# A two-layer hybrid diffusion step: shift and scale applied to token rows, squares on ScalarE, the router with tokens moving, sixteen ring slots for the experts

## The chip, the core and the metric

The kernel runs on one core of one Trainium2 chip. It is written as five programs, one for each engine: TensorE (PE) for matrix products and turns (transposes), VectorE (DVE), ScalarE (ACT), GpSimd (POOL) and SyncE (SP), which issues nearly all DMA transfers of weights. Semaphores join them. The metric is the device time of one execution in microseconds (us). The kernel before takes 3149.83 us, the median of three runs from 3146.45 to 3152.2.

## The reference, cut to what matters

640 tokens of 1024 elements (512 latent, 128 context) go through two layers and a final norm, all in float32:

```
mod = silu(c) @ w_mod[l] + b_mod[l]        # one row of 6*1024 for each group of tokens
shift1, scale1, gate1, shift2, scale2, gate2 = split(mod, 6)
h = rms_norm(x, g_norm1) * (1 + scale1) + shift1
x = x + gate1 * token_mixing(h, ...)       # w_in, four attentions, w_gate, w_branch, w_out
h = rms_norm(x, g_norm2) * (1 + scale2) + shift2
aff = softmax(h @ w_router)                # 16 experts
gate, idx = top_k(aff.T, cap)              # per expert: 64 latent and 16 context tokens
y[e] = (silu(h[idx[e]] @ w_g[e]) * (h[idx[e]] @ w_u[e])) @ w_d[e]
x = x + gate2 * scatter_add(gate * y)
```

The caches of the latent tokens and the keys and values that are also returned belong to the attentions, which the change does not touch but for where some buffers lie.

## The kernel before, in words

**Stages.** First comes the modulation: `w_mod` of both layers in 96 chunks of 512 KB. Then for each layer: first norm; 96 chunks of dense weights (w_in, gates, branches, attentions between them, w_out); second norm and router; 16 experts of 24 chunks each (w_e_gate, w_e_up and w_e_down, 4 MB apiece, 8 chunks apiece). A chunk is 128 partitions x 1024 floats. The experts of a layer are a hardware loop of seven turns with two experts in each, and two more experts behind it.

**The path of a chunk.** SP fills slot g modulo 8 of `ring` once TensorE has used up the chunk that lay there (`ring_used`; L514 in the modulation, L507 dense, L573 experts). ScalarE copies the chunk to one of four `high` slots as float32r, a shortened float32 (`split_high`, L1013). VectorE subtracts that copy from the chunk and puts the difference, `low`, in place of the ring slot (L1290 in line, L1724 in the experts); of every four chunks of the experts GpSimd splits one (L1893). TensorE then makes three products for each product of the reference: high by high, low by high, high by low (`three`, L445 to L447). Tokens are split the same way. A slot of `ring` is held from the start of its load to the last product on it, a slot of `high` from the copy on.

**The norm.** For a tile of 128 tokens VectorE sums squares (L1374), ScalarE takes the root (L1053), VectorE multiplies the tokens by the reciprocal (L1388) into `xn`, TensorE turns them into eight blocks of 128 channels in PSUM (L610), and ScalarE multiplies and adds there, in place, since now a partition is a channel: 4 instructions of 128 columns per half (`modulate`, L1063), with (1 + scale) times the gain in `amod` and the shift in `modcol`. ScalarE's copy (L1016) and VectorE's difference (L1295) give `hT_high` and `hT_low`, the turned tokens. For `amod` and `modcol` the modulation's rows of shift and scale are turned into columns by TensorE (L642); every third row, a gate, stays a row and is stored in device memory by a DMA that ScalarE issues (`mod_dram`).

**Router.** The turned tokens of a tile are the stationary operand (128 columns), and 16 columns of `w_router` move past them: 24 products per tile (L445 to L447). Softmax and top-k follow on VectorE and ScalarE (L1224 is the load of the exponent's table there).

**Experts' rows.** `xn` of the second norm, before shift and scale, lies in device memory (`xn_out`). GpSimd gathers 80 rows of an expert by an indirect DMA (L1886), TensorE turns them (L939), VectorE applies scale and shift in PSUM with four instructions per half (`rows_mod`, L1674 to L1677), then ScalarE splits high, VectorE low. The result of an expert leaves through VectorE (`y_half`, L1688) and an indirect DMA of GpSimd that adds 80 rows to the residual (L1908, the scatter); the residual is loaded again as the next layer's tokens or for the final norm (L1385).

**Order.** Each engine works its list strictly as written. The lists follow the chunks: at chunk g ScalarE copies chunk g + 4, VectorE or GpSimd subtracts chunk g + 4, and between chunks stand the token steps. In the experts `rows_mod` of the next expert stands at chunk 3 and its low part at chunk 5.

Of the kernel before, what the change touches and what calls it, by code (L numbers as in the profile page):

```python
# [7 lines left out]
F32 = mybir.dt.float32  # L8
# [9 lines left out]
T = (NS + NP) // P  # L18
# [16 lines left out]
HIGH = 4  # L35
N_MOD = 6 * D // NW
# [194 lines left out]
MOD_COLS = [sum(1 for r in range(q) if r % 3 < 2) for q in range(6 * L + 1)]  # L231
LOW_POOL = [sum(map(by_pool, range(g + 1))) for g in range(N_CHUNKS + HIGH)]
LOW_DVE = [g + 1 - LOW_POOL[g] for g in range(N_CHUNKS + HIGH)]


def hybrid_step(nc, x_prompt, x_sample, cache_diff_k, cache_diff_v, cache_na_k, cache_na_v, cache_swa_k,
# [7 lines left out]
    with ctx:  # L244
# [21 lines left out]
        hT = [sb("hT_high", [P, KD, T * P], F32R), sb("hT_low", [P, KD, T * P], F32R)]  # L266
        att_at = nc.sbuf_base
        att = sb("att", [P, 9952])
        U_at = nc.sbuf_base
# [32 lines left out]
        vmla = M[:, 1280:2816].rearrange("p (k n) -> p k n", k=6)  # L302
        ckvT = M[:, 2816:3584]
        cqT = M[:, 3584:4864].rearrange("p (k n) -> p k n", k=2)
        kvn_b = M[:, 4864:4992]
        merged = rows(M, 0, D)
        gate2_b = M[:, 3584:4608]
        gfin_b = M[:, 2560:3584]
# [4 lines left out]
        rtmp = oTr[:, 512:768]  # L313
        ybuf = oTr[:, 0:2048].rearrange("p (b n) -> p b n", b=2)
# [25 lines left out]
        modcol = sb("modcol", [P, L * 6 * KD * 2])  # L340
        amod = sb("amod", [P, L * 2 * KD * 2])
        gn_col = sb("gn_col", [P, L * 2, KD])
# [5 lines left out]
        modsum = U[0:2, 4096:5120]  # L348
        pair_sum = sb("pair_sum", [4, 2])
        st = sb("st", [P, 160])  # L350
        ss, var, sd, rstd = st[:, 0:5], st[:, 5:10], st[:, 10:15], st[:, 15:20]
# [19 lines left out]
        ring_full = [sem(f"ring_full{i}") for i in range(RING)]  # L371
# [5 lines left out]
        mod_row, mod_tr, mod_col = sem("mod_row"), sem("mod_tr"), sem("mod_col")  # L377
        mod_sum, mod_out = sem("mod_sum"), sem("mod_out")
        sum_ready = sem("sum_ready")
        amod_ready = sem("amod_ready")  # L380
        x_in = [sem(f"x_in{i}") for i in range(T)]
        mod_done = sem("mod_done")
        var_ready, sd_ready, xn_ready = sem("var_ready"), sem("sd_ready"), sem("xn_ready")
# [23 lines left out]
        gate1_in, gate2_in, gfin_in = sem("gate1_in"), sem("gate2_in"), sem("gfin_in")  # L407
# [70 lines left out]
        def gain_col(l, w, k, m):  # L478

            a = ((l * 2 + w) * KD + k) * 2 + (1 if m < TS else 0)  # L480
            return amod[:, a:a + 1]
# [1511 lines left out]
```

## Time and profile before

| | |
|---|---|
| median of three runs | 3149.83 us (3146.45 to 3152.2) |
| profiled execution | 3149.15 us, span 3147.3 us |
| TensorE busy | 2746.4 us (87%) |
| VectorE busy | 1984.2 us (63%) |
| ScalarE busy | 1599.6 us (51%) |
| GpSimd busy | 862.2 us (27%) |
| DMA | 587.46 MB, mean 187 GB/s |
| mean granted TensorE clock | 0.951 |

Busy time is the union of an engine's instructions over the whole span. The DMA share is the mean busy share of the core's 16 DMA engines. It is 0.9 or more in the modulation and in both stretches of experts, and far lower in the attentions between, so the mean of 187 GB/s says little of a single stage.

### The profile page before, as it was taken

The numbers are of one execution on the slowest core, as the hardware profiler recorded it, in microseconds if no ns is written. First come the engines' busy times: TensorE is split into PE (matmuls) and PEld (weight loads), VectorE is DVE, ScalarE is ACT, GpSimd is POOL, SyncE is SP. The second block draws the span as 40 slices with busy tenths as digits, with TensorE's granted clock in tenths as the row PEclk, the third lists the DMA queues.
The fourth block names the chain that finished last, engine by engine and source line by source line (L and its number), as shares of the span: only waits on it lengthen the run. The fifth ranks groups of instructions, "written<-read, shape, count | busy, mean of one in ns | idle before, by whom it ended". The sixth has DMA issues, their size and how long they took to land.

```text
span 3147.3 us, 41275 instructions
## 1 busy us (share of the span) xinstructions
PE 2746.4 (87%) x13702; PEld 1965.2 (62%) x13702; DVE 1984.2 (63%) x3185; ACT 1599.6 (51%) x2382; POOL 862.2 (27%) x513
## 2 busy tenths in 40 slices
PE   6869999999985988998979999998998689898984
PEld 2357777777774555555548777776777455555552
DVE  7853366435355888888865346644435788888885
ACT  5644444334233666666654444434324466666663
POOL 0003000311301444444441100111121254444443
PEclk9989999999996999999989999999997799999997
DMA  9932111211332999999982201211123599999996
GB/s 325 328 116 69 45 35 34 74 34 61 120 126 101 322 329 329 332 328 326 328 309 69 70 31 34 66 43 61 63 97 121 201 334 328 333 329 331 332 332 221
DMA packets 193419, 587.46 MB, mean 187 GB/s; under 512 B 26888, under 2 KB 36934, under 8 KB 193286
## 3 DMA queue, kind: packets, MB, share of 16 engines
q1 hardware_dynamic: 176886, 529.77, 48.1%
q0 software_dynamic: 16336, 55.81, 6.1%
q8 instruction: 80, 1.31, 0.2%
q14 instruction: 53, 0.43, 0.0%
q10 hardware_dynamic: 64, 0.13, 0.0%
HBM read 560.47 MB, written 25.16 MB: 186 GB/s over the span
## 4 chain that ended last, share of the span: by engine, by line
PE 56%; DVE 16%; issue 10%; DMA 8%; ACT 7%; POOL 1%; SPq 1%; ACTq 0%; DVEq 0%; POOLq 0%
PE bank L445 15%; PE bank L447 14%; PE bank L446 14%; DMA ring<-in_w_e_up 7%; DVE low L1724 4%; PE bank L835 4%; ACT high L1013 4%; PE bank L807 4%; DVE low L1290 3%; PE bank L825 2%; ACT bank L1063 1%; DVE xeT_low L1295 1%; DVE att L1374 1%; POOL low L1893 1%; DVE st L1551 1%
## 5 line engine op out<-in xcount | busy, mean ns | idle before, releaser
L1013 ACT ACTIVATE high<-ring 128x1024 fp32r<-128x1024 f32 (+1 forms) x1012 | 1047.4, 1050 | 538.2 <-PE bank L447 370.8
L1724 DVE TENSOR_TENSOR low<-ring,high 128x1024 fp32r<-128x1024 f32 (+1 forms) x564 | 836.6, 1515 | 233.1 <-ACT high L1013 232.4
L1893 POOL TENSOR_TENSOR low<-ring,high 128x1024 fp32r<-128x1024 f32 (+1 forms) x194 | 510.6, 2632 | 693.7 <-ACT high L1013 693.7
L445 PE MATMUL bank<-high,hT_high 128*128 128x512 f32 (+2 forms) x1280 | 517.0, 404 | 30.6 <-ACT sigr L1086 13.7
L445 PE MATMUL bank<-high,xeT_high 128*80 128x512 f32 x1024 | 422.3, 412 | 109.8 <-DVE xeT_low L1295 62.2
L447 PE MATMUL bank<-high,hT_low 128*128 128x512 f32 (+2 forms) x1280 | 483.6, 378 | 0.0
L446 PE MATMUL bank<-low,hT_high 128*128 128x512 f32 (+2 forms) x1280 | 482.1, 377 | 0.0
L446 PE MATMUL bank<-low,xeT_high 128*80 128x512 f32 x1024 | 411.8, 402 | 0.0
L447 PE MATMUL bank<-high,xeT_low 128*80 128x512 f32 x1024 | 411.4, 402 | 0.0
L1290 DVE TENSOR_TENSOR low<-ring,high 128x1024 fp32r<-128x1024 f32 (+2 forms) x254 | 302.1, 1221 | 112.7 <-ACT high L1013 111.1
L1184 ACT ACTIVATE att<-bank,st 128x640 f32<-128x640 f32 (+3 forms) x200 | 136.5, 683 | 348.3 <-DVE st L1556 253.6
L445 PEld LDWEIGHTS bank<-high,xeT_high 128*80 128x80 f32 x1024 | 155.4, 152 | 236.8 <-issue 72.8
L445 PEld LDWEIGHTS bank<-high,hT_high 128*128 128x128 f32 x1280 | 243.1, 190 | 82.7 <-ACT sigr L1086 18.3
L447 PEld LDWEIGHTS bank<-high,hT_low 128*128 128x128 f32 x1280 | 242.2, 189 | 44.6
L446 PEld LDWEIGHTS bank<-low,hT_high 128*128 128x128 f32 x1280 | 243.3, 190 | 32.0
L445 PE MATMUL bank<-high,hidT_high 128*80 128x512 f32 x512 | 204.6, 400 | 17.9 <-DVE hidT_low L1295 15.9
L1863 POOL TENSOR_TENSOR M<-M,sigr 128x512 f32<-128x512 f32 x60 | 102.6, 1729 | 416.9 <-DVE sigr L1481 416.9
L447 PEld LDWEIGHTS bank<-high,xeT_low 128*80 128x80 f32 x1024 | 155.8, 152 | 88.4 <-issue 7.6
L1551 DVE TENSOR_REDUCE st<-bank 128x1 f32<-128x640 f32 (+3 forms) x200 | 136.6, 683 | 113.4 <-PE bank L807 111.2
L446 PE MATMUL bank<-low,hidT_high 128*80 128x512 f32 x512 | 202.8, 396 | 0.0
L447 PE MATMUL bank<-high,hidT_low 128*80 128x512 f32 x512 | 201.6, 394 | 0.0
L446 PEld LDWEIGHTS bank<-low,xeT_high 128*80 128x80 f32 x1024 | 156.3, 153 | 71.7 <-issue 6.0
(240 smaller groups left out, 3503.8 us busy)
## 6 DMA issues: line engine op xcount, KB each, us to landing
ring<-in_w_e_down SPq DMA_DIRECT2D x260, 512.0 KB, 4.7
ring<-in_w_e_gate SPq DMA_DIRECT2D x256, 512.0 KB, 6.0
ring<-in_w_e_up SPq DMA_DIRECT2D x256, 512.0 KB, 7.2
ring<-in_w_mod SPq DMA_DIRECT2D x96, 512.0 KB, 6.0
ring<-in_w_gate SPq DMA_DIRECT2D x64, 512.0 KB, 3.8
ring<-in_w_in SPq DMA_DIRECT2D x24, 512.0 KB, 4.8
ring<-in_w_branch SPq DMA_DIRECT2D x16, 512.0 KB, 4.2
ring<-in_w_out SPq DMA_DIRECT2D x16, 512.0 KB, 4.7
```

Of the source, the lines that this page charges most:

```text
L445: nc.tensor.matmul(out, lhs[0], rhs_high, start=start, stop=False)
L446: nc.tensor.matmul(out, lhs[0], rhs_low, start=False, stop=False)
L447: return nc.tensor.matmul(out, lhs[1], rhs_high, start=False, stop=stop)
L807: ins = mm(ps[p % 2][:, col:col + w], qT[r0:r0 + rn, b, un["m"] * P:(un["m"] + 1) * P], kT[r0:r0 + rn, b, a:a + w], start=True, stop=True)
L835: ins = mm(bank(6, P, P + HD), probT[:, ui % 2, i * P:(i + 1) * P], v_src(un, kb), start=(i == 0), stop=(i == len(un["kb"]) - 1))
L1013: A(high[:, g % HIGH, :, 0:w], ring[:, g % RING, :, 0:w], ACT.Copy).then_inc(high_done, 1)
L1184: A(prob[:, p % 4, 0:w], ps[p % 2][:, 0:w], ACT.Exp, bias=negm[:, p % 8:p % 8 + 1], scale=SCALE[un["br"]], accum_out=sm[:, p % 8:p % 8 + 1 ...
L1290: V.tensor_tensor(low[:, g % RING, :, 0:w], ring[:, g % RING, :, 0:w], high[:, g % HIGH, :, 0:w].bitcast(F32), ALU.subtract).then_inc(low_ ...
L1551: then(V.tensor_reduce(mx[:, c8:c8 + 1], S[:, 0:w], AX.X, ALU.max))
L1724: V.tensor_tensor(low[:, (g + HIGH) % RING, :, 0:w], ring[:, (g + HIGH) % RING, :, 0:w], high[:, g % HIGH, :, 0:w].bitcast(F32), ALU.subtr ...
L1863: G.tensor_tensor(dst, dst, sig[:, m, :], ALU.add).then_inc(g_add, 1)
L1893: G.tensor_tensor(low[:, g % RING, :, 0:w], ring[:, g % RING, :, 0:w], high[:, g % HIGH, :, 0:w].bitcast(F32), ALU.subtract).then_inc(low_ ...
```

## The change

Five things change together.

1. **Ring.** In the experts `ring` has 16 slots and `high` 8. Eight of the slots are the old ring, the other eight lie in `att`, which the attentions use: five at its start, and three where `xn` (two tiles) and `sq` of the norm stand (`SLOT_E` gives the order; `plan_ring` works out which chunk a slot waits for). Of the `high` slots four are the old ones and four lie on `hT_high`. ScalarE, VectorE and GpSimd split eight chunks ahead instead of four. The first five loads into new slots wait for the last evacuation of the attention (`o_ev`), three more for the turns and the stores of the second norm. Dense weights keep 8 and 4.
2. **Shift and scale.** All 12 modulation rows stay rows: none is turned, each is copied to `modsum` (two slots) and stored, and rows of scale become (1 + scale) x gain on the way. GpSimd loads gain and shift, copied to all 128 partitions, and VectorE applies them to token rows ahead of the turn: one pass with reciprocal and gain, one that adds the shift. `modulate`, `rows_mod`, `modcol`, `amod` and the four column loads of the gains go; the stored `xn` that the experts gather is now shifted and scaled.
3. **Squares.** The sum of squares is a ScalarE instruction with an accumulator, followed by the root there.
4. **Router.** 16 columns of `w_router` are the stationary operand and 128 tokens move; the 16 x 128 logits are copied by ScalarE and turned back by TensorE, tile by tile, between the turns of the norm.
5. **Order.** The low parts of the second norm stand two tiles behind instead of one. GpSimd loads the first layer's tokens without waiting for the stored modulation rows, and the last four loads of the ring, which nothing used, go.

```diff
+RING_E = 16
+HIGH_E = 8
+SLOT_E = [8, 9, 10, 11, 12, 0, 1, 2, 3, 4, 5, 6, 7, 13, 14, 15]
...
+        a, h = (SLOT_E[e % RING_E], e % HIGH_E) if e >= 0 else (g % RING, g % HIGH)
...
-        ring = sb("ring", [P, RING, KC, NW])
-        low = over("low", [P, RING, KC, NW], ring_at, 0)
-        high = sb("high", [P, HIGH, KC, NW], F32R)
+        sb("ring_mem", [P, RING * KC * NW])
         att_at = nc.sbuf_base
         att = sb("att", [P, 9952])
+        ring = nc.alloc_sbuf_tensor_at("ring", [P, RING_E, KC, NW], F32, offset=(ring_at + 31) // 32 * 32)
+        low = over("low", [P, RING_E, KC, NW], ring_at, 0)
+        high = over("high", [P, HIGH_E, KC, NW], high_at, 0)
...
# SP, experts
-                        sp.wait_ge(ring_used, i * (2 * CH_EXP) + (g + k - RING + 1))
+                        if i is not None:
+                            sp.wait_ge(ring_used, i * (2 * CH_EXP) + SLOT_FREE[g + k])
+                        elif SLOT_FREE[g + k] is not None:
+                            sp.wait_ge(ring_used, SLOT_FREE[g + k])
+                        if i is None and g == g0 and k == 0:
+                            sp.wait_ge(o_ev, N_UNIT * (l + 1))
+                        if i is None and SLOT[g + k] == 13:
+                            sp.wait_ge(norm_tr, 2 * T * (2 * l + 2))
+                            for b in range(2):
+                                sp.wait_ge(xn_out[b], xn_store(l, 4 - b))
...
# PE, router
                 for m in range(T):
+                    pe.wait_ge(norm_low, 2 * (T * q2 + m + 1))
+                    for k in range(KD):
+                        ins = three(bank(6 + m % 2, 0, P)[0:NE, :], [t[:, k, :] for t in w_r2], hT[0][:, k, m * P:(m + 1) * P],
+                                    hT[1][:, k, m * P:(m + 1) * P], k == 0, k == KD - 1)
+                    ins.then_inc(lgT_full, 1)
                     if m + 3 < T:
                         norm_turn(q2, m + 3, 0)
-                    pe.wait_ge(norm_low, 2 * (T * q2 + m + 1))
-                    for k in range(KD):
-                        ins = three(bank(6, NE * m, NE * (m + 1)), [t[:, k, m * P:(m + 1) * P] for t in hT],
-                                    w_r2[0][:, k, :], w_r2[1][:, k, :], k == 0, k == KD - 1)
+                    if m:
+                        turn_logits(m - 1)
...
# ACT, modulation: every row is stored
+                if q >= 2:
+                    mod_store(q - 2)
...
-                if q >= 3 and q % 3 == 0:
-                    act.wait_ge(sum_ready, q // 3)
-                    act.dma_start(mod_dram[(q - 1) // 6][:, ...], modsum).then_inc(mod_out, 16)
...
# ACT, norm
+                    A(sq, xt_of(q)[:, m, :], ACT.Square, accum_out=ss[:, m:m + 1]).then_inc(sq_done, 1)
+                    act.wait_ge(sq_done, t + 1)
+                    A(sd[:, m:m + 1], ss[:, m:m + 1], ACT.Sqrt, bias=eps, scale=1.0 / D).then_inc(sd_ready, 1)
...
# DVE, norm
-                then(V.tensor_tensor_reduce(sq, xt[:, m, :], xt[:, m, :], 1.0, 0.0, ALU.mult, ALU.add, ss[:, m:m + 1]))
...
-                    V.tensor_scalar(xn[:, m % 2, :], xt[:, m, :], rstd[:, m:m + 1], None, ALU.mult).then_inc(xn_ready, 1)
+                    then(V.scalar_tensor_tensor(out=xn[:, m % 2, :], in0=xt[:, m, :], scalar=rstd[:, m:m + 1], in1=gain_b[q % 2][:, g, :],
+                                                op0=ALU.mult, op1=ALU.mult))
+                    V.tensor_tensor(xn[:, m % 2, :], xn[:, m % 2, :], shift_b[q % 2][:, g, :], ALU.add).then_inc(xn_ready, 1)
...
# POOL: gain and shift of a norm, for each group of tokens
+            def mod_in(q, g):
+                l, w = divmod(q, 2)
+                for dst, i in ((gain_b[w], 3 * w + 1), (shift_b[w], 3 * w)):
+                    pool.dma_start(dst[:, g, :], mod_dram[l, g:g + 1, i * D:(i + 1) * D].broadcast_to([P, D])).then_inc(gain_in[1 - g], 16)
```

**SP, from the last dense weights to the first expert.** The kernel before:

```order
L507 DMA ring<-in_w_out 128x2x512 [waits ring_used] x8
L573 DMA ring<-in_w_e_gate 128x1024 [waits ring_used] x8
L584 UNCONDITIONAL_BRANCH
L584 ISA
L573 ISA [waits ring_used]
L573 DMA ring<-in_w_e_up 128x1024
```

The same place in the changed kernel:

```order
L525 DMA ring<-in_w_out 128x2x512 [waits ring_used] x8
L599 DMA ring<-in_w_e_gate 128x1024 [waits o_ev]
L599 DMA ring<-in_w_e_gate 128x1024 x4
L599 DMA ring<-in_w_e_gate 128x1024 [waits ring_used] x3
L599 DMA ring<-in_w_e_up 128x1024 [waits ring_used] x5
L599 DMA ring<-in_w_e_up 128x1024 [waits xn_out1,xn_out0,norm_tr]
L599 DMA ring<-in_w_e_up 128x1024 x2
L612 UNCONDITIONAL_BRANCH
```

Before, eight chunks are issued ahead of the loop, each behind a slot that the dense weights free; now sixteen are, five of them behind the end of the attention and three behind the second norm's stores.

**VectorE, between top-k and the loop of the experts.** `idx_g` holds the list for the gather. The kernel before:

```order
L1655 COPY idx_g<-idxT 80x1
L1674 TENSOR_TENSOR bank<-bank,amod 128x4x64 [waits xe_tr]
L1675 TENSOR_TENSOR bank<-bank,amod 128x4x16
L1676 TENSOR_TENSOR bank<-bank,modcol 128x4x64 [waits exp_step]
L1677 TENSOR_TENSOR bank<-bank,modcol 128x4x16
...
L1295 TENSOR_TENSOR xeT_low<-bank,xeT_high 128x320 [waits xe_high] x2
L1290 TENSOR_TENSOR low<-ring,high 128x1024 [waits high_done] x6
```

The changed kernel:

```order
L1702 COPY idx_g<-idxT 80x1
L1344 TENSOR_TENSOR low<-ring,high 128x1024 [waits high_done] x3
L1349 TENSOR_TENSOR xeT_low<-bank,xeT_high 128x320 [waits xe_high] x2
L1344 TENSOR_TENSOR low<-ring,high 128x1024 [waits high_done] x6
L1762 UNCONDITIONAL_BRANCH
```

The eight instructions of shift and scale (the second four are left out above) are gone, and three splits of chunks 5 to 8 stand ahead of the rows' own.

**ScalarE, second norm and router.** `st` holds the sums, roots and reciprocals. The kernel before, from the last split of the dense weights' stage on:

```order
L1013 ACTIVATE high<-ring 128x1024 [waits ring_used,ring_full7]
L1053 ACT_TABLE_LOAD
L1053 ACTIVATE st<-st 128x1 [waits var_ready] x2
L1063 ACTIVATE bank<-bank,modcol,amod 128x128 [waits norm_tr]
L1063 ACTIVATE bank<-bank,modcol,amod 128x128 x3
L1016 ACTIVATE hT_high<-bank 128x4x128 [waits mod_done]
```

The changed kernel, at the end of the same stretch:

```order
L1039 ACTIVATE hT_high<-bank 128x4x128 [waits norm_tr] x4
L1257 ACTIVATE sigr<-bank 16x128 [waits lgT_full]
L1039 ACTIVATE hT_high<-bank 128x4x128 [waits norm_tr] x2
L1257 ACTIVATE sigr<-bank 16x128 [waits lgT_full] x4
L1036 ACTIVATE high<-ring 128x1024 [waits ring_used,ring_full8]
L1036 ACTIVATE high<-ring 128x1024 [waits ring_used,ring_full9]
L1036 ACTIVATE high<-ring 128x1024 [waits ring_used,ring_full10]
L1036 ACTIVATE high<-ring 128x1024 [waits ring_used,ring_full11]
L1273 ACT_TABLE_LOAD
L1273 ACTIVATE lg<-lg 128x80 [waits lg_sub]
```

The products and sums in PSUM are gone from ScalarE; five copies of logits have come, and behind them, ahead of the exponent, the copies of the experts' first four chunks.

## Rows read from the trace of the kernel before

**Rows 1.** Busy time by stretch; columns: busy us per engine, clock, DMA share, GB/s.

```profile
997.00:1641.00 644.00, 579.50 (x2552) 360.44 (x2552) 518.10 (x579) 437.81 (x479) 306.51 (x124) 0.97 0.94 327
...
2467.00:3107.00 640.00, 575.07 (x2548) 358.55 (x2546) 518.65 (x579) 439.65 (x480) 309.66 (x125) 0.98 0.93 326
```

**Rows 2.** DMA view of 1100 to 1600 us: speed in 40 slices, one issue.

```profile
GB/s 321 310 346 353 287 334 374 271 315 379 313 303 375 306 329 368 331 307 353 329 299 331 380 282 320 375 309 301 371 312 301 373 312 327 350 344 287 322 385 292
...
x_resid<-oTr,idx_s POOLq DMA_INDIRECT x12, 8.1
```

**Rows 3.** Busy time by stretches of 8 us in the experts, columns as above.

```profile
1008.00:1016.00 8.00, 8.00 (x43) 5.25 (x41) 5.03 (x5) 7.32 (x9) 2.86 (x2) 1.00 1.00 369
...
3084.00:3092.00 8.00, 5.33 (x27) 3.11 (x25) 6.42 (x7) 4.76 (x6) 3.09 (x2) 1.00 1.03 350
...
1224.00:1232.00 8.00, 6.59 (x22) 4.12 (x23) 8.00 (x11) 4.70 (x6) 2.50 (x1) 0.79 0.85 312
```

**Rows 4.** Chain of waits, 1200 to 1245 us: start, us, what.

```profile
1206.05 0.24 PE bank L447
...
1206.31 7.58 DMA ring<-in_w_e_up
```

**Rows 5.** Timeline of PE, one expert: start, us, instruction, idle before and releaser.

```profile
1216.27 0.46 PE L445 MATMUL bank<-high,xeT_high 128*80 128x512 f32 x1 [1.18 <-POOL low L1893]
...
1225.41 0.46 PE L445 MATMUL bank<-high,xeT_high 128*80 128x512 f32 x1 [1.91 <-DVE xeT_low L1295]
...
1239.38 0.46 PE L445 MATMUL bank<-high,hidT_high 128*80 128x512 f32 x1 [0.58 <-DVE hidT_low L1295]
```

**Rows 6.** DMA view of 0 to 150 us: speed in 40 slices.

```profile
GB/s 20 13 352 394 415 413 409 411 407 306 321 332 357 405 375 367 328 362 309 220 311 342 356 390 368 365 304 358 310 246 297 271 331 368 395 275 359 397 293 298
```

**Rows 7.** Timelines of DVE, PE and ACT, second norm and router, layer 0.

```profile
929.28 0.68 DVE L1604 TENSOR_TENSOR att<-bank,U 128x512 f32<-128x512 f32 x1
...
937.02 0.68 DVE L1604 TENSOR_TENSOR att<-bank,U 128x512 f32<-128x512 f32 x1
...
948.13 0.69 DVE L1295 TENSOR_TENSOR hT_low<-bank,hT_high 128x512 fp32r<-128x512 f32 x1 [1.31 <-ACT hT_high L1016]
...
963.44 0.24 DVE L1631 TENSOR_REDUCE lgs<-bank 128x5 f32<-128x80 f32 x1 [10.87 <-PE bank L447]
...
942.78 0.36 PE L445 MATMUL bank<-w_r_high,hT_high 128*128 128x16 f32 x1
...
963.04 0.36 PE L447 MATMUL bank<-w_r_high,hT_low 128*128 128x16 f32 x1
...
951.90 1.28 ACT L1224 ACT_TABLE_LOAD   x1
```

**Rows 8.** Costliest groups of the page, and timeline of DVE at the end.

```profile
L1290 DVE TENSOR_TENSOR low<-ring,high 128x1024 fp32r<-128x1024 f32 (+2 forms) x254 | 302.1, 1221 | 112.7 <-ACT high L1013 111.1
...
3136.18 1.28 DVE L1385 SCALAR_TENSOR_TENSOR att<-att,st,M 128x1024 f32<-128x1024 f32 x1
```

**Rows 9.** Timeline of DVE before the first expert of layer 0.

```profile
993.81 0.43 DVE L1674 TENSOR_TENSOR bank<-bank,amod 128x256 f32<-128x256 f32 x1 [5.80 <-PE bank L939]
...
995.94 1.09 DVE L1295 TENSOR_TENSOR xeT_low<-bank,xeT_high 128x320 fp32r<-128x320 f32 x2
```

**Rows 10.** Timelines of ACT and SP in the modulation stage.

```profile
91.52 8.02 ACT L1013 ACTIVATE high<-ring 128x1024 fp32r<-128x1024 f32 x8 [2.82 <-DVE U L1333]
...
105.01 3.90 ACT L1013 ACTIVATE high<-ring 128x1024 fp32r<-128x1024 f32 x4 [5.47 <-DVE U L1347]
...
2.31 2.96 SPq L498 DMA_DIRECT2D gn_col<-in_g_norm  x4
```

**Rows 11.** Timelines of DVE and PE at the entry of layer 0.

```profile
172.01 1.27 DVE L1333 TENSOR_TENSOR U<-bank,U 4x512 f32<-4x512 f32 x2
...
194.27 0.46 PE L445 MATMUL bank<-high,hT_high 128*128 128x416 f32 x1 [2.00 <-DVE hT_low L1295]
```

**Rows 12.** Timeline of POOL after the last expert.

```profile
3114.89 0.64 POOL L1930 DMA_DIRECT2D M<-in_g_final  x1 [4.38 <-DMA x_resid<-oTr,idx_s]
```

More of the change, by code:

```diff
@@ L370, in hybrid_step @@
         const_in = sem("const_in")
-        ring_full = [sem(f"ring_full{i}") for i in range(RING)]
+        ring_full = [sem(f"ring_full{i}") for i in range(RING_E)]
         ring_used = sem("ring_used")
@@ L1109, in ct_out @@
                     ins.then_inc(ct_ev, 1)
[L1112 removed]
+                rms(q1, 0)
                 for m in range(T):
                     if m + 1 < T:
[L1115 to L1116 removed]
+                        rms(q1, m + 1)
+                    norm_highs(q1, m)
+                    if l == 0 and m == 0:
+                        for b in range(2):
+                            act.wait_ge(mod_out[b], 16 * 3 * L)
                     if m:
@@ L1244, in expert @@
                         g = g0 + CH_GATE0 + e * CH_EXP + j
-                        if j == 4 and not last:
+                        if j == 2 and not last:
                             rows_high(1 - e, n_exp * 2 + 2)
@@ L1253, in expert @@
                                 high_part(hidT[0][:, 4 * half:4 * half + 4, :], bank(6 + half, 0, 4 * CAP), hidT_high)
-                        split_high(g + HIGH, i, NEXT_W if last and l + 1 < L and j >= 4 * NQ - HIGH else NW)
+                        if not last or j < CH_GATE0:
+                            split_high(g + HIGH_E, i)
+                        elif l + 1 < L and j < CH_GATE0 + HIGH:
+                            split_high(chunk_no(l + 1, j - CH_GATE0))
+                act.wait_ge(lg_full, l + 1)
+                for j in range(HIGH, HIGH_E):
+                    split_high(g0 + j)
                 rows_high(0, 2 * NE * l)
                 for j in range(CH_GATE0):
-                    split_high(g0 + j + HIGH)
+                    split_high(g0 + j + HIGH_E)
                 for half in range(2):
@@ L1617, in _ @@
                     split_low(chunk_no(l, c) + HIGH)
-                for m in range(T + 1):
+                for m in range(T + 2):
                     if m < T:
@@ L1699, in expert @@
                         if j == 3 and not last:
-                            rows_mod(1 - e, n_exp * 2 + 2, n_exp * 2 + 2)
-                        if j == 5 and not last:
                             rows_low(1 - e, n_exp * 2 + 2)
@@ L1779, in _ @@
                     pool.dma_start(xt1[:, m, :], tok_in(l, m)).then_inc(x_in[m], 16)
+                    if l and m < 2:
+                        mod_in(q1, 1 - m)
+                if l == 0:
+                    for b in range(2):
+                        pool.wait_ge(mod_out[b], 16)
+                    for g in (1, 0):
+                        mod_in(q1, g)
+                    for b in range(2):
+                        pool.wait_ge(mod_out[b], 16 * 3 * L)
                 def rope_rows(X, t0, tmp, heads, d4):
```

322 lines of the change are left out of this document (159 added, 163 removed).

## The prediction

> **What bounds the kernel now.** I read the busy time by stage first. Layer 0 spends 997 to 1641 us in its 16 experts, layer 1 2467 to 3107 us [rows 1]: 1284 of 3147.3 us. In both TensorE is busy about 90% and the DMA share is 0.93 to 0.94 at 326 to 327 GB/s. An expert needs 24 chunks of 512 KB (12.58 MB), a gather and a scatter of 80 rows of 4 KB (0.66 MB), together 13.24 MB; 16 of them are 212 MB, and 212 MB in 644 us is 329 GB/s, so the weights' stream and the stage take the same time. The next question is whether 327 is all that the DMA can give. The speed in 40 slices says no: it swings between 271 and 385 GB/s about every third slice, so once per expert [rows 2]. In 8 us stretches the share reaches 1.00 or more in 64 (33 in layer 0, 31 in layer 1; first and last of them in [rows 3]), and those average 360 GB/s; the third row there is a stretch of the other kind: share 0.85, 312 GB/s, TensorE at a mean clock of 0.79.
>
> The chain of waits tells what makes the dip: products back to back, then a transfer of 7.58 us that could be issued only when a product gave its slot back, and then the splits [rows 4]. Eight slots hold the chunk in use, those being split and those on their way; one chunk at 360 GB/s takes 1.46 us, so some five are in flight and three are left for everything else. TensorE's idle gaps in one expert are 1.18 us (a chunk late), 1.91 us (the tokens' rows, after shift and scale on VectorE) and 0.58 us [rows 5]. The long one is also what the DMA dips after: no slot comes back while TensorE stands.
>
> **The experts.** Sixteen slots change two things. First, 16 chunks instead of 8 lie ready at the first product, since the first five new slots wait only for the end of attention and three for the stored tokens, all during the router. Second, up to 13 chunks are in flight, so a stop of 2 us on TensorE no longer empties the queue. After the first product 368 chunks and the rows are left: 368 x 0.524 + 10.5 = 203 MB; at 360 GB/s 565 us, plus 1.4 us until the first slot returns and some 4 us for the last chunk's two splits (1.0 and 1.2 us, from 3.90 for four in [rows 10] and 1221 ns in [rows 8]) and products: 570 us. TensorE's own floor is close: of 579.5 us busy [rows 1] the half clock takes 0.21 x 8 = 1.7 us per expert [rows 3], 27 us in all, which leaves 552, and 16 gaps of 0.58 us stay [rows 5]: 561 us. Two limits 9 us apart do not overlap fully, so I take 575 us, 69 us less in layer 0 and 65 us in layer 1: -134 us. The ends: 561 us (-162), and a stream that stays at 327 GB/s and gains only the eight chunks, 203/0.327 + 5 = 626 us (-32).
>
> The gap of 1.91 us should go by itself: shift and scale no longer stand between the turn and the split. VectorE loses eight instructions per expert there, and ScalarE and VectorE now work eight chunks ahead instead of four (11 us of products), so an instruction that waits on them has cover. If that cover failed, the price would be the present gaps again, which the 327 GB/s end contains.
>
> Rule: the Trainium skill, page "DMA: Bandwidth & Descriptors", section "Specifications", puts HBM at about 358 GB/s for one core. By that the stage could not go under 203/0.358 + 5 = 572 us, and TensorE's floor would never be seen. The trace is above it for over 25 us: 394 to 415 GB/s in seven slices at the start [rows 6]. So I keep the faster end open.
>
> **Router and second norm.** Before, tiles of the second norm follow at 937.02 - 929.28 = 7.74 us, the last split ends at 948.13 + 0.69, and 96 products of the router run from 942.78 to 963.04 at one per 0.213 us at half clock, so softmax starts at 963.44 [rows 7]. The products are bound by TensorE, not by the norm: four tiles of 24 are queued. Now the logits of tile 0 come before the turn of tile 3, and tokens move (128 columns) past 16 resident columns. The new norm per tile on VectorE: residual 1.4, a wait of about 1.5 for square and root on ScalarE, reciprocal 0.16, two passes of 1.28 and 1.2 [rows 8], two splits 1.4: 7.0 us, and tile 2 no longer waits for tile 0's splits, so the last split ends near 941. TensorE: from 930 on five tiles of 24 x 0.13 (128 columns at half clock, 0.107, and some overhead) and two turns of 2 us: 951 at half clock, 944 if the clock stays up. I take 949 for the logits. But ScalarE has the four splits of the experts' first chunks (3.9 us) and the table load (1.28 us, at 951.90 before [rows 7], where it was hidden) after the last logits' copy, so the exponent comes near 953 instead of 964: -11 us per layer, -22 us. No row shows narrow weights with 128 moving columns. If the pitch stays 0.213 the gain is about 2; if moving columns cost twice the present pitch, the products take 51 us from 930 on and the layer loses 20. From below, -16.
>
> Behind the top-k the turn is followed directly by the split: 995.94 - 993.81 = 2.13 us of VectorE go [rows 9], one ScalarE pass of 0.44 comes into the open: -1.7 us per layer, -3.4 us.
>
> **The start.** Three things lengthen the first stage, which is bound by weights too. Five token loads and four loads of scale and shift (4.7 MB) now run beside the weights: 4.7/0.405 = 12 us at most, and 9 taken, as slices under 330 GB/s have room [rows 6]. Every modulation row is now stored and waited for by ScalarE; before, only every third. ScalarE stood 5.47 us before such a restart against 2.82 us [rows 10]; the new wait is one copy of 1.27 us behind the old point, seven more rows: I take +5 (0 to 7 x 2.65 = 19). Four column loads of 2.96 us of issue go [rows 10]: -3. Then the entry: from the last evacuation at 172.01 to the first dense product at 194.27 are 22.3 us [rows 11], with a store, its wait, and the token load. Now ScalarE squares at once after the last store: 6.2 us to the end of the last copy, 1.1 square, 1.28 table, 0.2 root, 0.2 + 1.28 + 1.2 on VectorE, 1.9 turn, 0.6 and 0.7 splits, 0.8 of signals: 15.5 us, -6.7. Sum +4 us (-12 to +23).
>
> **The rest.** Layer 1's entry: four more loads of 512 KB between the token tiles put tile 1 and the shift some 3 us later, and squares and sums cost what they save: +1 us (-2 to +6). The first norm of both layers runs beside dense products that set the pace: 0. The final norm loses a pass on VectorE and gains a table load in the open: -2 us (-5 to +2).
>
> Sum: -134 - 22 - 3.4 + 4 + 1 - 2 = -156 us. The profiled execution took 3149.15 us (span 3147.3), the median is 3149.83, so nothing is scaled: 3149 - 156 = **2993 us**.
>
> **The rivals.**
> - TensorE becomes the bound (561 us a stage) with the DMA at over 370 GB/s. For it: slices of 371 to 385 [rows 2]. Against: the mean of 360. 3149 - 162 - 22 = 2965 us.
> - The dips are not the slots' doing: the stream stays at 327 GB/s. For it: at a share of 0.94 little seems idle. Against: the stretches at 1.00 run 10% faster. 3149 - 32 - 22 = 3095 us.
> - Slower: the scatter falls behind. GpSimd waits for the scatter of an expert before it splits that expert's successor's chunk 15. The scatter is issued some 1.6 us after the last product, and TensorE wants chunk 15 split 15 x 1.45 = 22 us after it; less 2.6 us for the split, 17 us are allowed, 8.1 us are used [rows 2]. If the engines serve transfers in order of issue, 13 chunks ahead are 19 us and the scatter takes 25: TensorE stands 8 us per expert at 34.5 us of work, so 42.5 against 40.2 us now; 32 x 2.3 = +74, less 22: 3201 us. It decides once the scatter takes over 17 us. Against: alone on the engines the last scatter takes 1.40 of issue and 4.38 us more [rows 12], so five chunks in flight add 2.3 us, and thirteen in proportion 6: 12 us.
>   Of this the Trainium skill, page "DMA: Bandwidth & Descriptors", section "Queues, rings and completion order", says that each engine alternates between queues by packets. By that the scatter's queue waits little for the weights' queue and this rival falls; no row here separates the two.
> - The router's narrow products are slow (+20 a layer) with all else as forecast: 2993 + 62 = 3055 us.
>
> **How the numbers follow.** Forecast 0.55, TensorE-bound 0.14, same stream 0.16, slow router 0.07, slower by the scatter 0.08. The first two and the small terms reach down to 2945; the stream that stays and half of the mishaps reach up to 3095: range 2945 to 3095. A change under 0.2% (6 us) can't be told from none here. Faster by more 0.91, same 0.02, slower 0.07.
>
> **What would show it.** Right: an expert takes 36 us, the DMA share in both stages is at 1.0 and the speed at 355 to 365 GB/s without dips, no gap of TensorE on the tokens' rows, 16 chunks landed before the first expert product, the exponent 11 us earlier, the first dense product near 198 us. Wrong: an expert still takes 40 us; a share of 1.0 at 327 GB/s; GpSimd waiting on the scatter while TensorE waits on GpSimd; router products at 0.4 us.

## The result and the profile after

The changed kernel takes 3119.58 us (median of four runs, 3115.25 to 3128.04) beside 3149.1 us, the median of four runs of the kernel before, one more than above: ratio 0.9909, 95% interval 0.9883 to 0.9935. The forecast was 2993, the range 2945 to 3095: the sign was right, the time outside the range. The profiled execution is the slowest of the four, with a span of 3126.2 us, 21.1 less than before.

The two spans, in us, cut at the same points: the start of the first dense product, of the softmax's first row, of the first product of the experts and of the last `y_half`. The forecast is for the profiled execution.

| stretch | before | after | change | forecast |
|---|---|---|---|---|
| start to first dense product | 194.3 | 200.8 | +6.5 | +4 |
| dense, second norm, router: layers 0, 1 | 769.2, 769.2 | 762.9, 766.0 | -6.3, -3.2 | -11, -11 |
| softmax to first expert product | 33.6, 33.6 | 35.0, 34.9 | +1.4, +1.3 | -1.7, -1.7 |
| experts | 644.2, 641.8 | 632.3, 632.4 | -11.9, -9.4 | -69, -65 |
| experts' end to next dense product | 20.8 | 24.3 | +3.5 | +1 |
| end | 40.6 | 37.7 | -3.0 | -2 |

The error is in the experts: 113 of the 135 us by which the profiled execution missed (127 by the medians). The two stretches of experts after, columns as in [rows 1]:

```profile
999.00:1631.00 632.00, 579.32 (x2552) 363.84 (x2551) 570.34 (x456) 437.57 (x475) 308.26 (x124) 0.97 0.93 328
2456.00:3088.00 632.00, 579.04 (x2551) 364.12 (x2552) 567.56 (x453) 433.91 (x471) 306.64 (x123) 0.97 0.91 321
```

VectorE, the third busy time of a row, went from 518 to 570 us in layer 0 although it has 123 instructions fewer. The groups of the page that split chunks (VectorE, then GpSimd) say on which lines:

```profile
L1751 DVE TENSOR_TENSOR low<-ring,high 128x1024 fp32r<-128x1024 f32 x552 | 998.1, 1842 | 90.1 <-ACT high L1036 88.2
L1937 POOL TENSOR_TENSOR low<-ring,high 128x1024 fp32r<-128x1024 f32 (+1 forms) x193 | 542.3, 2847 | 490.4 <-ACT high L1036 490.3
```

The mean split of the experts on VectorE takes 1842 ns; outside the experts it took 1221 in the kernel before [rows 8]. One expert shows why. VectorE, timeline:

```profile
1209.28 2.49 DVE L1751 TENSOR_TENSOR low<-ring,high 128x1024 fp32r<-128x1024 f32 x2
1212.48 5.19 DVE L1751 TENSOR_TENSOR low<-ring,high 128x1024 fp32r<-128x1024 f32 x1 [0.71 <-ACT high L1036]
1217.60 0.88 DVE L1349 TENSOR_TENSOR xeT_low<-bank,xeT_high 128x320 fp32r<-128x320 f32 x2
1218.39 4.57 DVE L1751 TENSOR_TENSOR low<-ring,high 128x1024 fp32r<-128x1024 f32 x2
...
1224.09 1.27 DVE L1731 TENSOR_TENSOR U<-sigr,bank 80x512 f32<-80x512 f32 x2
1225.28 1.21 DVE L1751 TENSOR_TENSOR low<-ring,high 128x1024 fp32r<-128x1024 f32 x1
...
1226.54 6.72 DVE L1751 TENSOR_TENSOR low<-ring,high 128x1024 fp32r<-128x1024 f32 x4
1233.19 0.87 DVE L1349 TENSOR_TENSOR hidT_low<-bank,hidT_high 128x320 fp32r<-128x320 f32 x2
```

GpSimd in the same stretch:

```profile
1210.18 1.59 POOL L1956 DMA_INDIRECT x_resid<-oTr,idx_s  x1 [5.51 <-DVE oTr L1714]
1211.31 5.27 POOL L1937 TENSOR_TENSOR low<-ring,high 128x1024 fp32r<-128x1024 f32 x2
1219.47 2.41 POOL L1937 TENSOR_TENSOR low<-ring,high 128x1024 fp32r<-128x1024 f32 x1 [2.89 <-ACT high L1036]
```

And TensorE's waits there:

```profile
1218.69 0.45 PE L475 MATMUL bank<-high,xeT_high 128*80 128x512 f32 x1 [0.40 <-DVE xeT_low L1349]
1224.81 1.09 PE L994 MATMUL bank<-ident,U 80*128 80x80 f32 x8 [0.34 <-DVE U L1731]
1233.80 0.45 PE L475 MATMUL bank<-high,hidT_high 128*80 128x512 f32 x1 [2.34 <-DVE hidT_low L1349]
```

Behind the scatter GpSimd finds two chunks ready and splits both in a row, 5.27 us. One VectorE split, 1.2 us alone, that starts during the first of them ends 1.09 us after the second, so it takes 5.19 us. VectorE is then late for everything behind it in its list, the product of the hidden values and their low part too, and TensorE stands for 2.34 us where it stood for 0.58 [rows 5]. The gap of 1.91 us in [rows 5] went, as forecast, to 0.40; another took its place. GpSimd has such a pair in nearly every expert: 13 in the 550 us from 1010, starting 1052.92, 1092.83, 1132.86 and so on. In the kernel before there is none. Over the same 550 us VectorE's splits take 156 us more than 1.21 us apiece; in the kernel before 75.

The DMA view of 1100 to 1600 us, as in [rows 2]:

```profile
GB/s 351 274 343 395 294 347 390 270 352 359 307 354 372 327 271 375 338 337 349 343 293 354 368 297 348 393 263 362 362 302 368 376 289 323 367 316 347 347 358 252
...
x_resid<-oTr,idx_s POOLq DMA_INDIRECT x12, 8.0
```

The dips once per expert are still there, now beside twice the slots. In 550 us SyncE's queue waits 362 us for a slot that TensorE gives back, 375 in the kernel before. So the dips follow TensorE's stops, and more slots do not take them away. The scatter lands after 8.0 us, against 8.1 before.

The router, VectorE's first residual of the second half and the softmax's first row. The residual in the kernel before (the softmax's row there is in [rows 7]), then both after:

```profile
905.49 0.69 DVE L1604 TENSOR_TENSOR att<-bank,U 128x512 f32<-128x512 f32 x1 [2.47 <-PE bank L447]
```

```profile
917.16 0.69 DVE L1651 TENSOR_TENSOR oTr<-bank,U 128x512 f32<-128x512 f32 x1 [5.42 <-PE bank L477]
...
963.65 0.23 DVE L1678 TENSOR_REDUCE lgs<-bank 128x5 f32<-128x80 f32 x1
```

These are 46.5 us. The same two points lie 58.0 us apart before (905.49 and 963.44), so the term is -11.5, in both layers.

### The profile page after: what moved, and what is told of

It reads as the page before. It is cut to its first block, busy times and chain, and to the rows that moved or that the text cites. A ratio compares the mean times of both kernels' runs of the same rounds, so it can differ in the third digit from the quotient of the medians.

```text
span 3126.2 us, 40748 instructions
## 1 busy us (share of the span) xinstructions
PE 2739.9 (88%) x13616; PEld 1935.5 (62%) x13616; DVE 2097.3 (67%) x2876; ACT 1577.3 (50%) x2278; POOL 874.9 (28%) x528
## 4 chain that ended last, share of the span: by engine, by line
PE 67%; DVE 18%; issue 8%; ACT 4%; DMA 2%; SPq 0%; DVEq 0%; ACTq 0%; POOL 0%; POOLq 0%
PE bank L475 18%; PE bank L476 17%; PE bank L477 17%; DVE low L1751 8%; PE bank L850 4%; PE bank L822 4%; DVE low L1344 2%; PE bank L840 2%; ACT high L1036 1%; DMA ring<-in_w_mod 1%; DVE U L1731 1%; PE bank L654 1%; PE bank L653 1%; PE bank L634 1%; DVE st L1598 1%
## 5 line engine op out<-in xcount | busy, mean ns | idle before, releaser
L1751 DVE TENSOR_TENSOR low<-ring,high 128x1024 fp32r<-128x1024 f32 x552 | 998.1, 1842 | 90.1 <-ACT high L1036 88.2
L1937 POOL TENSOR_TENSOR low<-ring,high 128x1024 fp32r<-128x1024 f32 (+1 forms) x193 | 542.3, 2847 | 490.4 <-ACT high L1036 490.3
L475 PE MATMUL bank<-high,xeT_high 128*80 128x512 f32 x1024 | 408.9, 399 | 13.6 <-DVE xeT_low L1349 13.6
L1344 DVE TENSOR_TENSOR low<-ring,high 128x1024 fp32r<-128x1024 f32 (+2 forms) x263 | 312.8, 1218 | 142.0 <-ACT high L1036 140.6
L477 PE MATMUL bank<-high,xeT_low 128*80 128x512 f32 x1024 | 404.9, 395 | 0.0
L476 PE MATMUL bank<-low,xeT_high 128*80 128x512 f32 x1024 | 404.5, 395 | 0.0
L475 PE MATMUL bank<-high,hidT_high 128*80 128x512 f32 x512 | 214.4, 419 | 69.3 <-DVE hidT_low L1349 63.6
L476 PEld LDWEIGHTS bank<-low,hT_high 128*128 128x128 f32 x1280 | 245.2, 192 | 32.7
L476 PE MATMUL bank<-low,hidT_high 128*80 128x512 f32 x512 | 213.2, 416 | 0.0
L477 PE MATMUL bank<-high,hidT_low 128*80 128x512 f32 x512 | 211.2, 412 | 0.0
```

Of the source, the lines that this page charges most:

```text
L475: nc.tensor.matmul(out, lhs[0], rhs_high, start=start, stop=False)
L476: nc.tensor.matmul(out, lhs[0], rhs_low, start=False, stop=False)
L477: return nc.tensor.matmul(out, lhs[1], rhs_high, start=False, stop=stop)
L1344: V.tensor_tensor(low[:, SLOT[g], :, 0:w], ring[:, SLOT[g], :, 0:w], high[:, HSLOT[g], :, 0:w].bitcast(F32), ALU.subtract).then_inc(low_dv ...
L1751: V.tensor_tensor(low[:, SLOT[ahead], :, :], ring[:, SLOT[ahead], :, :], high[:, HSLOT[ahead], :, :].bitcast(F32), ALU.subtract).then_inc( ...
L1937: G.tensor_tensor(low[:, SLOT[g], :, 0:w], ring[:, SLOT[g], :, 0:w], high[:, HSLOT[g], :, 0:w].bitcast(F32), ALU.subtract).then_inc(low_po ...
```

## The experiments

All run on one core, each beside the kernel before on the same chip; there the median of the kernel before was 3149 to 3155 us, so rows a few us apart do not differ. "Stage" is first expert product to last `y_half` in us, layers 0 and 1, of the profiled execution. All but e4 are the changed kernel with the edit named, of which the telling lines are shown; where `high` has four slots, the lists of the last expert of a layer are cut to match, and where GpSimd's share changes, so do the counts that TensorE waits for.

| kernel | ring / high | GpSimd splits | stage | median us | ratio, 95% |
|---|---|---|---|---|---|
| before | 8 / 4 | every 4th | 644, 642 | 3149.1 | 1 |
| changed | 16 / 8 | every 4th | 632, 632 | 3119.6 | 0.9909 (0.9883 to 0.9935) |
| e1_all_v | 16 / 8 | none | 565, 567 | 2998.2 | 0.9500 (0.9483 to 0.9517) |
| e3_ring8 | 8 / 4 | every 4th | 595, 593 | 3045.4 | 0.9655 (0.9639 to 0.9671) |
| e4_before_all_v | 8 / 4 | none | 605, 602 | 3086.7 | 0.9789 (0.9772 to 0.9806) |
| e5_all_v_ring8 | 8 / 4 | none | 608, 609 | 3053.9 | 0.9679 (0.9661 to 0.9696) |
| e6_hid_early | 16 / 8 | every 4th | 607, 608 | 3071.9 | 0.9742 (0.9715 to 0.9769) |
| e7_all_v_hid | 16 / 8 | none | 558, 558 | 2976.6 | 0.9442 (0.9417 to 0.9467) |
| e8_high4 | 16 / 4 | every 4th | 570, 569 | 2995.3 | 0.9493 (0.9475 to 0.9511) |
| e10_pool_8th | 16 / 8 | every 8th | 566, 566 | 2993.4 | 0.9487 (0.9470 to 0.9504) |
| f1_pool_4ahead | 16 / 8 | every 4th | 571, 572 | 3006.4 | 0.9525 (0.9504 to 0.9544) |
| f2_high4_hid | 16 / 4 | every 4th | 559, 558 | 2972.1 | 0.9421 (0.9405 to 0.9438) |
| f3_all_v_high4 | 16 / 4 | none | 569, 566 | 2991.4 | 0.9482 (0.9466 to 0.9499) |
| g1_split_first | 16 / 8 | every 4th | 570, 570 | 2998.7 | 0.9511 (0.9495 to 0.9528) |

**All splits on VectorE (e1).**

```diff
 def by_pool(g):
-    return g >= CH_MOD and g % 4 == 3 and (c >= CH_DENSE or (c < HIGH and l > 0))
+    return False
...
```

> The changed kernel, but VectorE makes all 24 splits of an expert's chunks and GpSimd none. Theory A (the two engines do not run at the same time on these operands): before this edit one expert costs 18 splits of 1.15 us, 6 GpSimd splits of 2.4 us and 4.8 us of other VectorE work, 39.9 us in a row, which is the 39.5 us measured. With the edit 24 x 1.15 + 4.8 = 32.4 us, less than TensorE's 36: a stage of experts takes 575 to 595 us instead of 632, the whole 3005 to 3045 us, the VectorE split falls from a mean of 1842 ns to 1150 to 1250. Theory B (the DMA gives no more than about 338 GB/s over a stage): the stage stays at 627 to 632 us, the whole at 3110 to 3120. Theory C (the engines are independent, VectorE is simply full): six more splits of 1.84 us make an expert 11 us longer, the whole 3300 us or more.

VectorE got a third more splits and became faster: 1221 ns each. The busy times of 550 us of experts:

```profile
1010.00:1560.00 550.00, 542.15 (x2499) 349.21 (x2497) 509.36 (x542) 431.75 (x469) 104.58 (x29) 1.00 1.01 373
```

TensorE is busy 542 of 550 us at full clock, the DMA gives 373 GB/s at a share of 1.01. It is A's case, 8 to 10 us a stage better than its range; B and C fall: 338 GB/s was no ceiling.

**The ring as before, the rest changed (e3).**

```diff
-RING_E = 16
-HIGH_E = 8
-SLOT_E = [8, 9, 10, 11, 12, 0, 1, 2, 3, 4, 5, 6, 7, 13, 14, 15]
+RING_E = 8
+HIGH_E = 4
+SLOT_E = list(range(8))
...
```

> The changed kernel with 8 slots of ring and 4 of high in the experts as before, all else of the change kept. It says what the deeper ring alone was worth. Theory A: the sum of VectorE and GpSimd work per expert is the same, so depth hardly matters: stage 632 to 640 us, whole 3115 to 3140 us. If the depth brought all that the experts gained (10 to 12 us a stage): 3140 to 3150. The prediction's theory (slots set the speed): gaps of 1.18 us for a late chunk return and the speed dips after each gap.

Neither expectation held: with half the slots the kernel is 74 us faster than the changed one.

```profile
1010.00:1560.00 550.00, 523.23 (x2384) 328.73 (x2383) 461.05 (x431) 411.31 (x451) 294.07 (x117) 1.00 0.98 358
```

Eight slots carry 358 GB/s. An expert costs 595/16 = 37.2 us, less than the 39.9 that theory A adds up for splits in a row, so A in its strict form fell as well: part of GpSimd's work finds VectorE waiting.

**The kernel before, all splits on VectorE (e4).** Same edit as e1.

> The kernel before, but VectorE makes all splits of the experts' chunks. Theory A: VectorE needs 24 x 1.15 + 7.4 = 35 us per expert, the row with GpSimd goes, and what is left is the ring of 8 slots: an expert takes 37 to 39 us, the whole 3040 to 3110 us. Theory B: 3140 to 3150, since the weights' stream is as fast as it can be. Theory C: 3300 us or more.

In range: 39 us less per stage without touching the ring or the lists. The kernel before has no pair, so GpSimd's splits cost time there without one.

**The hidden values' splits earlier (e6).**

```diff
-                        if j == (2 * NQ if last else 3 * NQ + 1):   # ACT
+                        if j == (2 * NQ if last else 3 * NQ):
...
-                        if j == (2 * NQ if last else 3 * NQ + 2):   # DVE
+                        if j == (2 * NQ if last else 3 * NQ):
```

> The changed kernel with the two splits of the turned hidden values moved forward in the lists: ScalarE's by one chunk, VectorE's by two chunks. Theory A: the wait of 2.34 us per expert is where VectorE's backlog comes out; moved forward, the backlog comes out at the next chunks: gap on the hidden values under 0.6 us, but new waits on low, gain 0 to 20 us, 3100 to 3120. Rival (only the place in the list is at fault): the 2.34 us fall to 0.5 and nothing takes their place: 30 x 1.8 = 55 us, 3065 us.

48 us, next to the rival. The wait on the hidden values went, but GpSimd's pairs stayed (14 in 550 us) and TensorE waits 15.5 us there on GpSimd's chunks: backlog remains. So 25 us a stage (632 to 607) come back with the pairs kept, by moving what stands behind them in VectorE's list; without pairs the same move gives 7 to 11 (e7, f2).

**Eight slots, all on VectorE (e5).** The edits of e1 and e3.

> The changed kernel with all splits on VectorE and with 8 slots of ring and 4 of high in the experts. Beside the kernel that has all splits on VectorE and 16 slots (stage 565 to 567 us, whole 2998 us) it says what the sixteen slots are worth once GpSimd's splits are out of the way. The prediction's theory (eight slots hold the stream under 330 GB/s): stage over 620 us, whole over 3100 us. Theory A (VectorE and GpSimd in one row were the limit, not the slots): 575 to 590 us, whole 3010 to 3045 us, since the kernel before with all splits on VectorE still has 603 us with eight more instructions for shift and scale.

A miss by about 20 us a stage in the profiled execution, which is the slowest of five by 14 us; the median, 3053.9, misses by 9. TensorE waits 23.1 us for the hidden values in 550 us. With eight slots it gains nothing to take GpSimd's splits away: e3, which has them, is 8.5 us lower, and the intervals overlap.

**Sixteen of ring, four of high (e8).**

```diff
-HIGH_E = 8
+HIGH_E = 4
...
```

> The changed kernel with 16 slots of ring, but 4 of high, so that the three engines split four chunks ahead; GpSimd splits every fourth. With 8 and 4 slots the stage takes 594 us, with 16 and 8 632 us. If eight slots of high are what costs (GpSimd finds two chunks ready behind the scatter and holds VectorE for 5.2 us): 585 to 597 us, whole 3030 to 3050 us. If the sixteen slots of ring, or the transfers that they put in flight, are what costs: 625 to 635 us, whole 3110 to 3125 us.

The first case, and 15 us a stage better than its range: the sixteen slots are good (595 to 570), the eight of high are what costs 62 us a stage. The split groups there:

```profile
L1751 DVE TENSOR_TENSOR low<-ring,high 128x1024 fp32r<-128x1024 f32 x558 | 819.5, 1506 | 157.5 <-ACT high L1036 157.5
L1937 POOL TENSOR_TENSOR low<-ring,high 128x1024 fp32r<-128x1024 f32 (+1 forms) x193 | 504.8, 2615 | 549.2 <-ACT high L1036 549.2
```

**e1 with e6 (e7).**

> The changed kernel with all splits on VectorE and the hidden values' splits moved forward as well. TensorE waits only 4.4 us for these in 550 us of experts once VectorE splits alone, so at most 9 us in all can go: 2989 to 2998 us. If the moved splits get in the way of the chunks: 3000 to 3010 us.

Better than the first range by 12 us; TensorE is busy 545.0 of 550 us.

**Half the dose (e10).** GpSimd splits a chunk where c % 8 is 7 instead of g % 4 is 3.

> The changed kernel, but GpSimd splits every eighth chunk of the experts instead of every fourth, VectorE the rest: half the dose. Theory A (what GpSimd's splits take from VectorE): three of six GpSimd splits of 2.4 us per expert become VectorE splits of 1.15 us, the sum falls from 39.9 to 36.2 us, close to TensorE's 34.5 to 35.5: stage 570 to 600 us, whole 3005 to 3060 us. If only two splits of GpSimd in a row do the harm, it goes fully with half the dose, since eight chunks lie between two of them: 2998 to 3010 us. If GpSimd's share did not matter: 3110 to 3125 us.

The second case: with half the dose all of the harm is gone, 566 us, as much as with none, and 5 us under the range given.

**GpSimd held back (f1).**

```diff
+                    if (g - CH_MOD) % CH_LAYER >= CH_DENSE + HIGH:
+                        pool.wait_ge(ring_used, n - HIGH)
                     pool.wait_ge(high_done, n)
```

> The changed kernel with 16 and 8 slots, GpSimd splitting every fourth chunk, and one added wait: GpSimd begins a split only when TensorE has used the chunk four places earlier. ScalarE and VectorE still work eight ahead. Theory A' (eight slots of high cost because GpSimd runs ahead, finds two chunks ready behind the scatter and holds VectorE for 5.2 us, from which VectorE does not recover): stage 565 to 585 us, whole 2990 to 3030 us, no GpSimd split of twice the length. Rival (the order of ScalarE's and VectorE's lists with eight high slots is what costs, whenever GpSimd works): stage 620 to 640 us, whole 3100 to 3130 us.

The added wait takes 113 us off. GpSimd's splits are then longer (3071 ns), VectorE's shorter (1503), and no pair is left.

**Four of high, hidden values early (f2).** The edits of e8 and e6.

> 16 slots of ring, 4 of high, GpSimd every fourth chunk, and the hidden values' splits moved forward. Before that edit TensorE waits 8.3 us for the hidden values in 550 us of experts. If they go and nothing comes: 2976 to 2987 us. If VectorE's chunks, only four ahead, are then late: 2995 to 3010 us.

The lowest median of all, 5.8% under the kernel before; its interval and e7's overlap.

**Sixteen and four, all on VectorE (f3).** The edits of e1 and e8.

> 16 slots of ring, 4 of high, all splits on VectorE. With 8 of high the stage is 565 us, with 8 and 4 slots 607 us. If the ring's depth is what the 42 us are: 565 to 575 us, whole 2995 to 3010 us. If the depth of high is, because VectorE with 24 splits has no cover four ahead: 600 to 610 us, whole 3045 to 3060 us.

569 and 566: without GpSimd's splits the ring's depth is worth 31 us a stage by the medians (half of 3053.9 - 2991.4, if all of it lies there) and some 40 by the profiled executions, the depth of high nothing.

**One split in front of the scatter (g1).**

```diff
+                    if not last:
+                        split_low(g0 + at + CH_EXP + HIGH, i)
                     pool.wait_ge(y_ready, n_exp + 2)
...
-                        for j in range(HIGH, 2 * HIGH + 1, HIGH):
+                        for j in range(2 * HIGH, 2 * HIGH + 1, HIGH):
                             split_low(g0 + at + CH_EXP + j, i)
```

> The changed kernel with 16 and 8 slots and no added wait; in GpSimd's list alone one split per expert (the seventh chunk of the next w_e_up) moves from behind the scatter to ahead of the wait for the expert's result. If the two splits in a row behind the scatter are the cause: no split of twice the length, stage 565 to 590 us, whole 2990 to 3040 us. If it is enough that GpSimd may run up to eight chunks ahead, in whatever order: stage 615 to 640 us, whole 3090 to 3130 us.

No engine does more or less, only GpSimd's order differs, and 121 us go. GpSimd's timeline around one scatter:

```profile
1222.15 2.50 POOL L1937 TENSOR_TENSOR low<-ring,high 128x1024 fp32r<-128x1024 f32 x1 [3.13 <-ACT high L1036]
1224.80 2.22 POOL L1958 DMA_INDIRECT x_resid<-oTr,idx_s  x1 [0.16 <-issue]
1228.24 2.40 POOL L1937 TENSOR_TENSOR low<-ring,high 128x1024 fp32r<-128x1024 f32 x1 [1.22 <-ACT high L1036]
1233.79 2.54 POOL L1937 TENSOR_TENSOR low<-ring,high 128x1024 fp32r<-128x1024 f32 x1 [3.15 <-ACT high L1036]
```

The busy times of the same 550 us:

```profile
1010.00:1560.00 550.00, 537.20 (x2477) 345.98 (x2476) 473.96 (x450) 428.34 (x467) 300.84 (x122) 1.00 1.00 370
```

Splits stand one at a time, and the stage takes 570 us; the forecast for it was 575. TensorE is idle 12.8 us in these 550, in the changed kernel 52.7 in 632, at a clock of 1.00 here and 0.97 there: some 40 of the 62 us a stage are its waits, and much of the rest is the clock that it was granted.

## Why the prediction was wrong

- **The step that failed** in the experts' term, -134 us where -21 were measured: "ScalarE and VectorE now work eight chunks ahead instead of four (11 us of products), so an instruction that waits on them has cover", and with it the sentence that the 327 GB/s end (626 us a stage) contains the price if that cover failed; the stage took 632. Working ahead also let GpSimd's splits pair up behind the scatter, and no term added what VectorE and GpSimd cost each other. The page of the kernel before had a row for it that the prediction did not use, VectorE's splits in the experts, 294 ns over the mean of the same instruction elsewhere [rows 8]:

```profile
L1724 DVE TENSOR_TENSOR low<-ring,high 128x1024 fp32r<-128x1024 f32 (+1 forms) x564 | 836.6, 1515 | 233.1 <-ACT high L1013 232.4
```

  Moving one of GpSimd's splits (g1) brings the whole forecast back: 3119.6 to 2998.7, where 2993 was predicted. That it comes so close is in part luck: 575 us rested on a stream of 360 GB/s, and g1's runs at 370. That the pairs cost the 62 us is shown by g1, which changes the order alone; f1, e8 and e10 break the pairs by other edits, which also hold GpSimd back or halve its share. That VectorE and GpSimd cost each other time without pairs is shown by e4. The sum of both engines' work is not the rule: e8 and g1 have the same splits as the changed kernel.
- On this the Trainium skill, page "SBUF — State Buffer", section "SBUF: two separate sides", says that VectorE (with two SBUF inputs, against a GpSimd operation that reads SBUF) and GpSimd share a port pair, that the one which starts first holds it for its whole instruction, and that the other blocks fully. The trace agrees in kind: 5.19 us for a split that takes 1.2 alone, beside 5.27 us of GpSimd. That GpSimd's second split goes ahead of the waiting VectorE one is the row's, not the page's. The prediction did not weigh this rule, and it spoke against the change.
- **What the slots hold up**: half right. The prediction gave nearly all of the experts' gain to the ring. With 8 and 4 slots (e3) the stage falls 49 us (644 to 595) without a new slot. Shift and scale no longer stand between turn and split there: TensorE's wait for the rows, 26.4 us of 550 in the kernel before, is gone. 16 slots with 4 of high give 25 more (595 to 570). "The long one is also what the DMA dips after" was the right reading of [rows 4, 5]; that sixteen slots would end the dips was not. Nor were up to 13 chunks in flight: a chunk's load landed 4.7 to 5.4 us after its issue (medians, 1100 to 1600 us), which at 339 GB/s is some 3 or 4 chunks, an estimate.
- **The DMA's limit**: 360, the mean of the stretches at a full share, was too low for a ceiling. With TensorE unhindered the stream runs at 373 GB/s over 550 us (e1). The rule of the Trainium skill, page "DMA: Bandwidth & Descriptors", section "Specifications" (about 358 GB/s), differs from that row, and the 572 us a stage that follow from it from the 558 of e7; the measurement decides.
- **TensorE's floor** of 561 us: confirmed, 558 in e7, where TensorE is busy 545.0 of 550 us at a clock of 1.00. One term of it was misread: 1.7 us per expert, 27 in all, carry one slow stretch over to every expert, while the stage's mean clock of 0.97 [rows 1] makes 17 of 579.5 us.
- **Router and second norm**: right, -11.5 for -11. (The prediction's terms add up to 949.6 there, not 951; it took 949.) The last tiles' products ran faster than taken. ScalarE's copies of the last three tiles' logits:

```profile
955.55 0.27 ACT L1257 ACTIVATE sigr<-bank 16x128 f32<-16x128 f32 x1 [2.14 <-PE bank L477]
957.30 0.27 ACT L1257 ACTIVATE sigr<-bank 16x128 f32<-16x128 f32 x1 [1.48 <-PE bank L477]
958.99 0.27 ACT L1257 ACTIVATE sigr<-bank 16x128 f32<-16x128 f32 x1 [1.43 <-PE bank L477]
```

  So 24 products take 1.7 us, 0.07 each and not 0.13. The 0.13 was for the half clock: from 953.00 to 955.40, at a granted clock of 0.50, the products follow each other every 0.107 us, and from 956 to 959, at 1.00, every 0.06. What follows is ScalarE's four copies and VectorE's three splits of the experts' chunks, which stand in front of the softmax.
- **Behind the top-k**: +1.4 for -1.7. The 2.13 us of shift and scale went, but three splits of VectorE now lie on the gather's issue. VectorE, then GpSimd, then GpSimd in the kernel before:

```profile
988.95 3.48 DVE L1344 TENSOR_TENSOR low<-ring,high 128x1024 fp32r<-128x1024 f32 x3
```

```profile
989.88 3.39 POOL L1929 DMA_INDIRECT U<-x_normed,idx_g  x1 [23.95 <-DVE idx_g L1702]
```

```profile
988.87 0.96 POOL L1886 DMA_INDIRECT U<-x_normed,idx_g  x1 [34.09 <-DVE idx_g L1655]
```

  The first gather's issue takes 3.39 us in place of 0.96 in the kernel before, and ends 0.8 us after those splits do. With four of high (e8) they stand elsewhere, the issue takes 0.96 us again, and the stretch is 32.6 and 32.7 us in the two layers.
- **The start**: +6.5 for +4. The last evacuation of modulation rows comes at 184.30 in place of 172.01 [rows 11], +12.3 where the terms add up to +11; the entry behind it is 16.5 us, forecast 15.5. Layer 1's entry (+3.5 for +1) and the end (-3.0 for -2) lie in their ranges.
- **Dense products**: -11.5 by the router should be left of the second line of the table, but only 6.3 and 3.2 are. TensorE's waits are the same (idle 41.1 us of layer 0's dense stretch before, 41.0 after, cut at the residual above); its clock is not (1.00 and 0.99 there, 1.00 and 0.98 in layer 1). Two stretches of the changed kernel behind the same wait for `low`, then two of the kernel before:

```profile
900.00:910.00 10.00, 7.08 (x28) 5.39 (x27) 5.66 (x7) 4.24 (x4) 0.00 (x0) 0.89 0.62 210
910.00:920.00 10.00, 10.00 (x36) 7.90 (x35) 3.12 (x4) 1.37 (x3) 0.57 (x1) 0.77 0.00 0
```

```profile
890.00:900.00 10.00, 7.08 (x32) 5.60 (x31) 4.38 (x6) 5.52 (x5) 0.00 (x0) 1.00 0.58 182
900.00:910.00 10.00, 10.00 (x45) 8.27 (x45) 6.70 (x10) 0.20 (x1) 0.70 (x2) 1.00 0.20 82
```

  The same busy 7.08 us of 10, and the granted clock falls in one and not in the other. It differs between kernels that are alike there: for layer 0 this line of the table is 759.1 us in g1 and 768.2 in e1. What decides it stays open; the term 0 was right but for that.
- **The rivals**: the scatter is not late (8.0 us against 8.1). By the estimate above thirteen chunks were not in flight, so whether they would hold it up no run shows. The rule of the Trainium skill quoted for it, page "DMA: Bandwidth & Descriptors", section "Queues, rings and completion order", is not put to the test by that row. The slow narrow products fell. The rival "the stream stays at 327 GB/s" came nearest: the changed kernel's experts run at 328 and 321 GB/s, and the dips stayed; as a limit of the DMA 327 fell (373 in e1). What held the change back came from GpSimd's list all the same, by what it splits and not by what it sends.

## What to carry to other kernels

Where a trace shows two engines slowing each other, price that before adding depth. Here more buffers let the slower engine bunch its work, and the faster one paid; the same work one at a time cost next to nothing with sixteen slots. A buffer is worth having only as deep as every engine on it may be let ahead; here sixteen slots of weights helped and eight of splits hurt, until one split changed places. The dips of the DMA after each stop of TensorE were an echo here, and not a cause.

## What the runs showed of the hardware

- A VectorE subtraction of 128x1024 from SBUF takes 1.2 us, and up to 5.25 us in the changed kernel while GpSimd runs two of its own in a row (2.4 us each alone). The waiting one did not get in between the two in any of 13 pairs.
- Three of VectorE's splits in a row stretched GpSimd's issue of an indirect DMA from 0.96 to 3.39 us.
- One core's DMA carried 373 GB/s over 550 us, above the average of the kernel before in its best stretches of the experts (360).
